# Order of the split-precision products in the second feed-forward matrix: both products of the high weights first

## The edit

In the products with the second matrix, each half chunk now waits for its high weights alone, issues for all eleven tiles the two products with the high weights, then waits for the low weights and issues the eleven products with them. Number, operands and bank of the matmuls stay as they are. In the last output tile of the last stage, the work put between the tiles (`between`) comes between the high products.

```diff
@@ -2068,15 +2068,21 @@
                     if d >= 2:
                         pe.wait_ge(s_x, 8 * (s + 1) + d - 1)
                     for half in range(2):
-                        pe.wait_ge(s_lo, n0 + FT + 2 * d + half + 1)
+                        pe.wait_ge(s_hi, n0 + FT + 2 * d + half + 1)
                         pe.wait_ge(s_gl, g0 + HALF * (half + 1))
                         for kk in range(HALF):
                             if half == 0 and kk == 4 and FT + d in turned_at[s]:
                                 ada_turn(s, turned_at[s][FT + d])
-                            last = mm3(bank[:, 0:T], wtile(half, kk, P, 0, P), hidden(half * HALF + kk),
-                                       half == 0 and kk == 0, half == 1 and kk == HALF - 1)
+                            for p, part in enumerate(hidden(half * HALF + kk)):
+                                nc.tensor.matmul(bank[:, 0:T], wtile(half, kk, P, 0, P)[0], part,
+                                                 start=(half == 0 and kk == 0 and p == 0), stop=False)
                             if between:
                                 between(half, kk)
+                        pe.wait_ge(s_lo, n0 + FT + 2 * d + half + 1)
+                        for kk in range(HALF):
+                            last = nc.tensor.matmul(bank[:, 0:T], wtile(half, kk, P, 0, P)[1],
+                                                    hidden(half * HALF + kk)[0],
+                                                    start=False, stop=(half == 1 and kk == HALF - 1))
                         last.then_inc(s_used, 1)
 
                 def finish(half, kk):
```

## The program it belongs to

```python
def swiglu(h, w1, w2):
    a, b = jnp.split(h @ w1, 2, axis=-1)      # w1: 1024 x 5632
    return (jax.nn.silu(a) * b) @ w2          # w2: 2816 x 1024

def half_ffn(x, mod, j, g, w1, w2):
    return x + 0.5 * gate_of(mod, j) * swiglu(modulated_norm(x, g, mod, j), w1, w2)
```

## The kernel as it stood

| | |
|---|---|
| time, median of 3 runs | 1643.89 us (1642.5 to 1644.64) |
| profiled execution, its own time | 1642.38 us |
| span of the profiled execution | 1640.5 us |
| TensorE matmuls busy | 1589.7 us (97% of the span) |
| VectorE busy | 1128.1 us (69%) |
| ScalarE busy | 662.9 us (40%) |
| GpSimd busy | 180.7 us (11%) |
| DMA | 262.43 MB, mean 160 GB/s |
| mean granted TensorE clock | 0.991 |
| chain that ended last | PE 84%, DVE 10%, ACT 2% |

### One profiled run, no edit

How to read it: one execution, slowest core, us unless ns; L and a number is a source line. 1 busy time by engine, 2 the same in 40 slices (tenths; PEclk the granted TensorE clock), 3 DMA queues, 4 the chain that set the end, 5 groups by cost and what they waited for, 6 DMA issues and landing times.

```text
span 1640.5 us, 27507 instructions
## 1 busy us (share of the span) xinstructions
PE 1589.7 (97%) x10946; PEld 1545.3 (94%) x10946; DVE 1128.1 (69%) x1687; ACT 662.9 (40%) x958; POOL 180.7 (11%) x308
## 2 busy tenths in 40 slices
PE   5999999999999999999999999999999999999998
PEld 3999999989899999999999999989999899999997
DVE  4688886774557888878778876657767778743333
ACT  3443332244445333323533332357666545333223
POOL 0011222101000111111011111003122000000000
PEclk8999999999999999999999999999999999999999
DMA  9687655655223776666477665543322335544342
GB/s 306 159 224 236 202 170 167 190 169 197 78 90 104 211 208 191 184 185 200 131 209 207 192 179 174 179 147 116 115 93 85 110 103 149 174 115 126 107 129 85
DMA packets 351285, 262.43 MB, mean 160 GB/s; under 512 B 17097, under 2 KB 328898, under 8 KB 351170
## 3 DMA queue, kind: packets, MB, share of 16 engines
q1 hardware_dynamic: 326178, 191.03, 40.2%
q0 software_dynamic: 20224, 67.12, 12.7%
q10 hardware_dynamic: 4768, 2.62, 0.5%
HBM read 257.59 MB, written 3.15 MB: 159 GB/s over the span
## 4 chain that ended last, share of the span: by engine, by line
PE 84%; DVE 10%; ACT 2%; SPq 2%; issue 1%; DMA 1%; DVEq 0%; ACTq 0%
PE bank L1776 25%; PE bank L1778 24%; PE bank L1777 24%; DVE w_lo L1136 3%; DVE acc L1159 2%; PE bank L1796 2%; SPq L537 1%; ACT w_hi L683 1%; PE bank L1963 1%; DVE xl L1295 1%; DVE xf L1285 1%; DMA first_ada<-in_ada_w 1%; PE bank L2115 1%; PE bank L1808 1%; PE bank L2290 1%
## 5 line engine op out<-in xcount | busy, mean ns | idle before, releaser
L1136 DVE TENSOR_TENSOR w_lo<-w_raw,w_hi 128x2048 fp32r<-128x2048 f32 (+1 forms) x188 | 390.5, 2078 | 301.9 <-ACT w_hi L683 301.6
L1776 PE MATMUL bank<-xh,w_hi 128*128 128x384 f32 (+1 forms) x1664 | 567.7, 341 | 4.9 <-DVE g_raw L1416 2.6
L1778 PE MATMUL bank<-xh,w_lo 128*128 128x384 f32 (+1 forms) x1664 | 559.3, 336 | 0.0
L1777 PE MATMUL bank<-xl,w_hi 128*128 128x384 f32 (+1 forms) x1664 | 558.7, 336 | 0.0
L683 ACT ACTIVATE w_hi<-w_raw 128x2048 fp32r<-128x2048 f32 (+1 forms) x188 | 325.3, 1730 | 263.5 <-PE bank L1778 261.9
L1776 PEld LDWEIGHTS bank<-xh,w_hi 128*128 128x128 f32 x1664 | 312.5, 188 | 8.8 <-DVE g_raw L1416 3.6
L1777 PEld LDWEIGHTS bank<-xl,w_hi 128*128 128x128 f32 x1664 | 312.6, 188 | 0.4
L1778 PEld LDWEIGHTS bank<-xh,w_lo 128*128 128x128 f32 x1664 | 312.4, 188 | 0.0
L1159 DVE SCALAR_TENSOR_TENSOR acc<-ada,cond,acc 128x512 f32<-128x512 f32 x392 | 283.6, 765 | 17.2 <-DMA ada<-in_ada_w 3.6
L1776 PE MATMUL bank<-gg,w_hi 128*128 128x384 f32 x768 | 261.4, 340 | 4.6 <-DVE w_lo L1136 4.6
L1777 PE MATMUL bank<-gg,w_hi 128*128 128x384 f32 x768 | 259.2, 337 | 0.0
(11 more groups left out here) (222 smaller groups left out, 1479.6 us busy)
## 6 DMA issues: line engine op xcount, KB each, us to landing
w_raw<-in_ffn_w SPq DMA_DIRECT2D x176, 512.0 KB, 5.0
ada<-in_ada_w POOLq DMA_DIRECT2D x224, 256.0 KB, 3.8
w_raw<-in_mix_w_in SPq DMA_DIRECT2D x56, 512.0 KB, 4.6
w_raw<-in_ffn_w SPq DMA_DIRECT2D x64, 384.0 KB, 3.5
w_raw<-in_ffn_w SPq DMA_DIRECT2D x64, 320.0 KB, 3.9
first_ada<-in_ada_w SPq DMA_DIRECT2D x8, 1024.0 KB, 13.4
ada<-in_ada_w POOLq DMA_DIRECT2D x16, 512.0 KB, 4.7
w_raw<-in_mix_w_out SPq DMA_DIRECT2D x16, 512.0 KB, 4.6
```

Source lines behind the costliest of these rows:

```text
L1136: nc.vector.tensor_tensor(w_lo[slot][:, 0:size], w_raw[slot][:, 0:size], w_hi[slot][:, 0:size].bitcast(F32), ALU.subtract).then_inc(s_lo, 1)
L1776: nc.tensor.matmul(out, ah, bh, start=first, stop=False)
L1777: nc.tensor.matmul(out, ah, bl, start=False, stop=False)
L1778: return nc.tensor.matmul(out, al, bh, start=False, stop=last)
```

## A guess before measuring

TensorE was taken to bound the kernel where the change acts; 3.3, 2.5 and 1.4 us sum to 7.2 us, from 1643.9 to 1636.7; with 0.5 us kept back, 1637.2 us, between 1634.8 and 1641.5 us.

## Timing with the edit

New time over old: 0.9965, so close to no change.

The changed kernel takes 1638.41 us (median of 20 runs, 1634.41 to 1640.9), against 1642.97 us of the kernel before (20 runs, 1637.16 to 1647.56). The ratio is 0.9965, 95% interval 0.9955 to 0.9975, so the gain is clear of noise. The medians lie 4.6 us apart; the ratio stands for 5.8 us, and its interval for 4.1 to 7.4 us. The profiled execution took 1638.06 us, with a span of 1636.2 us, 4.3 us less than before.

The account below looks back on a forecast made before the run.

Parts of the forecast that it names:

- the lowered clock: First feed-forward stage, behind the 3.28 us idle time: granted clock 0.50, then 0.63; without the idle time another 2.5 us return.
- the second gap: At 704.45 us, TensorE idle at a half-chunk start until VectorE has made the low weights; hiding it gives 1.4 us.
- The first gap: First feed-forward stage, before the matmul at 250.69 us: 22 high products cover TensorE's wait for low weights, giving 3.3 us.
- Half a microsecond kept for a late transfer: TensorE, nearly 6 us ahead, may meet a late raw tile of the half chunk after next; 0.5 us kept.
- Added waits cost nothing: At half-chunk starts the added wait is normally fulfilled before it is reached, and fulfilled waits show no gap now.
- quiet stages gain nothing: The other two feed-forward stages show no such idle time for the low weights and gain nothing.

## Afterwards

### Why the prediction was right, and what it mis-sized

The prediction was 1637.2 us, within 1634.8 to 1641.5; the kernel took 1638.41 us. A gain of 6.7 us was forecast, from 1643.9 us, and the medians moved by 4.6 us, from 1642.97. The direction and the main mechanism were right; two terms of the sum, the lowered clock and the second gap, were too large. A half chunk below is one load of the second matrix's weights with its 33 matmuls, 22 with the high weights and 11 with the low ones.

- **The main cause: TensorE no longer waits for VectorE's low weights at two starts of a half chunk.** This was the prediction's mechanism. Before the change TensorE stood idle there for 4.6 us; after it the idle time is 0.3 us, and the time fell from 1642.97 to 1638.41 us, ratio 0.9965 (0.9955 to 0.9975). With the change in the first feed-forward stage alone, where 3.3 of the 4.6 us lie, the kernel took 1638.1 us, ratio 0.9977 (0.9966 to 0.9988). With the old order of products and the low weights merely made earlier by VectorE, it took 1639.03 us, ratio 0.9974 (0.9962 to 0.9987). The order pays because it hides the wait, not by itself: in the two stages without such a wait it gave 1642.44 us beside 1642.62 us.
- **The first gap, forecast at 3.3 us: right.** The half chunk that held it went from 9.16 to 5.72 us. The 22 high products cover the time until the low weights are there; the matmuls with the low weights start at 250.32 us, when the low tile has been ready for some 0.4 us. The 22 took 3.8 us, not the 3.6 that the prediction had from 61 starts in 10 us: 8 of those starts were short transposes.
- **The lowered clock behind the gap, forecast at 2.5 us as a loss of every execution: this is the step that was wrong.** The prediction read one profile, in which TensorE ran at 0.50, that is 1.2 GHz, after the 3.3 us of idle time. The size fits that profile, but in a second profile of the same kernel, taken on another chip, with the same idle time of 3.28 us, the clock stayed at 1.00, and the second matrix of the first stage took 98.0 us instead of 100.4. Of three profiles with the gap open (the third is of the kernel with the new order only in the two stages without a gap), two had the drop. And the change doesn't abolish such drops: in the first profile of the changed kernel one came at about 335 us, where the first mixer begins and TensorE waits for its norm, and the stretch to the mixer's output took 125.0 us instead of 123.4; in its second profile none came there. The Trainium skill, page "TensorE: Matmul & The Clock Gate", section "What's actually happening", says of the clock's rise at the start of a kernel that the window of activity is free-running and that the point of transition therefore varies. The traces agree in that the fall varies too: same kernel, same gap, 0.50 in one execution and 1.00 in another.
- **Over many runs the clock gave back less than 2.5 us; an estimate is 0.6 us.** A half clock of 6.8 us, as behind the gap, lowers the mean granted clock of a run of 1640 us by 0.002. Had each run of the kernel before lost it and no run of the changed kernel, the means would lie that far apart; they are 0.9907 (35 runs) and 0.9913 (20 runs), 0.0006 apart with a standard error of 0.0005. Within one kernel a run is longer by about 1 us for each 0.001 that its clock is lower, hence the 0.6 us, with a standard error of about 0.5.
- **What is left is the wait itself.** The runs with a mean clock of 0.992 took 1641.8 us before (8 runs) and 1637.8 after (4 runs). A line with one slope through all runs of both gives 3.8 us less at the same clock (standard error 0.4), where 4.6 us of idle time went and some were lost again, as the next items say. The same comparison gives 4.5 us (0.4) for the low weights merely made earlier, and 3.2 us (0.5) for the change in the first feed-forward stage alone, whose gap was 3.3 us. With the gaps filled by matmuls that nobody reads, so that TensorE never idles there but still gets the low weights as late as before, the kernel took 1641.65 us, ratio 0.9995 (0.9982 to 1.0008), at a mean clock of 0.9910: that interval lies above that of the changed kernel. By itself it holds both the full 2.5 us of the clock and nothing.
- **The second gap, forecast at 1.4 us: gone, but worth only 0.7 us in the profiles.** Its half chunk shrank from 7.26 to 5.72 us, yet the second matrix of that stage only from 95.8 to 95.1 us, since most of the half chunks behind the adaLN transposes then took 5.83 instead of 5.72 us at the same granted clock of 1.00. That is not the new order's doing: the kernel with the old order and the early low weights shows the same 95.1 us and the same 5.83.
- **Half a microsecond kept for a late transfer: right.** TensorE, now ahead, met the raw tile of the half chunk after next 0.32 us late. In the same half chunk before the change there was no such wait.
- **Added waits cost nothing, quiet stages gain nothing: right as far as seen.** Half chunks of 5.72 us are the same with two waits and with three.

That the forecast came within 1.2 us of the measured time is in part luck: its gain was 2.1 us too large, and the three runs that it started from had a median 0.9 us above that of 20 runs.

The first profiles of the two kernels add up as follows, from the starts of the matmuls: 0.7 us less before the change acts at all, 5.0 us less in the first stage (3.4 of the gap, 2.7 of the clock, less 0.4 for the late transfer and 0.7 for the slower pace), 1.6 us more at the first mixer through the new drop, 0.7 us less in the second stage, nothing over the second mixer, where both have a drop, and 0.5 us more in the rest: 4.3 us less, the difference of the spans.

### What to carry to other kernels

When a product is split in parts that become ready one after the other, issue first everything that needs only the early part, and wait for the late part at its first use; here it cost nothing to be seen where the operands were already there, and it was worth about the idle time that it covered (3.8 of 4.6 us at the same clock). Moving the producer's work ahead of something less urgent did the same. The idle time stood alike in both profiles of the kernel before, the lowered clock behind it in one of them: count such a drop as a chance, take a second profile before booking it, compare the mean granted clock over many runs, and look whether another idle place takes the drop over.

### What the runs showed of the hardware that was not expected

- The same idle time of 3.28 us was followed by a granted clock of 0.50 in one execution and of 1.00 in another. The extra time where it dropped was 2.4 to 2.7 us. At the first mixer, where TensorE stands idle for no more than 1.5 us at a time, a half clock of 6.8 us came in two of eight profiles and cost 1.6 to 1.7 us.
- The granted clock isn't all of TensorE's pace. At 1.00, rows of half chunks of 33 equal matmuls take either 5.72 or 5.83 us (173 or 177 ns a matmul), and the pace was often seen to change at the half chunk with the transposes, in the kernel before also elsewhere (from the third half chunk of its third feed-forward stage on). The starts of ScalarE's high splits, each released by the end of a half chunk, show it. In the kernel before, second feed-forward stage:

```profile
728.53 1.38 ACT L683 ACTIVATE w_hi<-w_raw 128x1408 fp32r<-128x1408 f32 x1 [4.34 <-PE bank L1778]
734.25 1.39 ACT L683 ACTIVATE w_hi<-w_raw 128x1408 fp32r<-128x1408 f32 x1 [3.23 <-PE bank L1778]
739.97 1.38 ACT L683 ACTIVATE w_hi<-w_raw 128x1408 fp32r<-128x1408 f32 x1 [4.33 <-PE bank L1778]
```

and in the changed kernel, same stage:

```profile
723.42 1.38 ACT L683 ACTIVATE w_hi<-w_raw 128x1408 fp32r<-128x1408 f32 x1 [4.45 <-PE bank L2083]
729.25 1.38 ACT L683 ACTIVATE w_hi<-w_raw 128x1408 fp32r<-128x1408 f32 x1 [3.34 <-PE bank L2083]
735.08 1.38 ACT L683 ACTIVATE w_hi<-w_raw 128x1408 fp32r<-128x1408 f32 x1 [4.45 <-PE bank L2083]
```

  The steps are 5.72 us above and 5.83 us below. Both paces occur with either order of products; what sets them was not tried and stays open.
- Single runs of the same kernel lay up to 10 us apart, 1637.16 to 1647.56 us, more than twice what the change moved. Most of that goes with the mean granted clock of the run: of the 35 runs beside the experiments, the three at 0.986 took 1647.2 us on average and the seven at 0.993 took 1639.3 us. In the profiles the clock differed in the first 55 us, behind the gap and at the mixers.
